# Stick-breaking attention: values summed by parts, with a multiply-add scan and one sigmoid per tile

## The diff under test

With S[s] the product of (1 - beta) over the keys from s on, a[s] = S[s+1] - S[s], and the sum of a[s] v[s] can be regrouped as a sum of (a suffix value) times (v[s] - v[s-1]). The scan now computes r[s] = r[s+1] * (1 - beta[s]) + beta[s], from the right and starting at 0, which is 1 - S[s]. Only sigmoid(z) is taken; 1 - beta is made on GpSimd; the scan's result is what TensorE transposes, and it multiplies `v_diff`, made once from v by a copy shifted by one token and a subtraction. All copies into `aT` are on ScalarE, over three PSUM banks instead of two. The first half of `xT` is loaded by SyncE, after `v_diff` is made.

```diff
+        rest_early = at(180, "rest_early", [P, 2, SEQ])
+        rest_late = at(172, "rest_late", [P, 2, SEQ])
...
-        BETAS = 5
+        BETAS = RESTS = 4
...
-            return [(turns_before[m] + n, TURN_BANKS[(turns_before[m] + n) % 2], 4 * n, min(4 * n + 4, i + 1))
+            return [(turns_before[m] + n, TURN_BANKS[(turns_before[m] + n) % 3], 4 * n, min(4 * n + 4, i + 1))
...
# SyncE
             stack_load(2)
             stack_load(3)
+            sp.wait_ge(a_free, A_PROJ)
+            sp.wait_ge(s_pads, 6)
+            sp.dma_start(v_diff[1:P, :, :], v_all[0:P - 1, :, :]).then_inc(s_shift, 16)
+            sp.dma_start(v_diff[0:1, 1:TC, :], v_all[P - 1:P, 0:TC - 1, :]).then_inc(s_shift, 16)
             sp.dma_start(xT[:, :, tok(1)], ...).then_inc(s_x_in[HT], 16)
+            sp.wait_ge(s_vdiff, TC)
+            for n in range(HT):
+                sp.dma_start(xT[:, 2 * n:2 * n + 2, tok(0)], ...).then_inc(s_x_in[n], 16)
             for h in range(4, HEADS):
                 stack_load(h)
...
# GpSimd
+            pool.memset(v_diff[0:1, 0, :], 0.0).then_inc(s_pads, 1)
...
             for m in range(M):
                 n = (tile_at(m)[1] + 1) * P
-                pool.wait_ge(s_sig, 2 * (m + 1))
-                pool.wait_ge(s_scan, m + 1)
-                pool.tensor_tensor(beta[m % BETAS][:, 0:n - 1], beta[m % BETAS][:, 0:n - 1], rest[:, m % 3, 1:n],
-                                   ALU.mult).then_inc(s_a, 1)
+                b = beta[m % BETAS]
+                pool.wait_ge(s_sig, m + 1)
+                if m == 2:
+                    for slot in range(2):
+                        pool.wait_ge(s_spill[slot], 64 * NQ)
+                if m >= RESTS:
+                    pool.wait_ge(s_aT_ps, turns_before[m - RESTS + 1])
+                pool.tensor_scalar(rest[m % RESTS][:, 0:n], b[:, 0:n], -1.0, 1.0, ALU.mult,
+                                   ALU.add).then_inc(s_rest, 1)
+                if m < TC:
+                    if m == 0:
+                        pool.wait_ge(s_shift, 32)
+                    pool.tensor_tensor(v_diff[:, m, :], v_all[:, m, :], v_diff[:, m, :],
+                                       ALU.subtract).then_inc(s_vdiff, 1)
...
# TensorE: scores waits for one sigmoid per tile, turn(m) for the scan, values(w, part) for s_vdiff too
-                        mm = pe.matmul(o[:, lo:], v_all[:, j, hp * P + 64 * g:hp * P + 64 * (g + 1)],
+                        mm = pe.matmul(o[:, lo:], v_diff[:, j, hp * P + 64 * g:hp * P + 64 * (g + 1)],
...
# ScalarE
-                    if s >= 3:
-                        act.wait_ge(s_a, s - 2)
-                    act.activation(rest[:, s % 3, 0:n], z, ACT.Sigmoid, scale=-SB_SCALE).then_inc(s_sig, 1)
+                    if s >= BETAS:
+                        act.wait_ge(s_scan, s - BETAS + 1)
+                    act.activation(beta[s % BETAS][:, 0:n], z, ACT.Sigmoid, scale=SB_SCALE).then_inc(s_sig, 1)
...
-                        if by_dve(m, first):
-                            continue
...
-                    if w == W - 1:
-                        for n in range(HT):
-                            act.dma_start(xT[:, 2 * n:2 * n + 2, tok(0)], ...).then_inc(s_x_in[n], 16)
...
# VectorE
-                dve.wait_ge(s_sig, 2 * m + 1)
-                dve.tensor_tensor_scan(r[:, ::-1], r[:, ::-1], ps[:, STILL_BANK, 0:1].broadcast_to([P, n]), 1.0,
-                                       ALU.mult, ALU.bypass).then_inc(s_scan, 1)
+                dve.wait_ge(s_rest, m + 1)
+                dve.tensor_tensor_scan(r[:, ::-1], r[:, ::-1], b[:, ::-1], 0.0, ALU.mult, ALU.add).then_inc(s_scan, 1)
```

More of the change, by code:

```diff
@@ L154, in layer_program @@
         r3 = laid(204,
-                    [("beta", [P, 4, SEQ], F32)],
+                    [("v_diff", [P, TC, HALF], F32)],
                     [("mk_hi", [P, DC, MEM], F32R), ("mk_lo", [P, DC, MEM], F32R)])
         r4 = laid(32,
-                    [("rest", [P, 3, SEQ], F32),
+                    [("beta", [P, 3, SEQ], F32),
                      ("aT", [P, AT_BLOCKS, 2 * P], F32)],
@@ L215, in layer_program @@
         pool_lo = [a_lo_t[half][:, c, :] for half in range(2) for c in range(QC)]
-        rest, aT = r4["rest"], r4["aT"]
-        BETAS = 5
-        beta = [*(r3["beta"][:, n, :] for n in range(4)), beta_last[:]]
+        aT, v_diff = r4["aT"], r3["v_diff"]
+        BETAS = RESTS = 4
+        beta = [*(r4["beta"][:, n, :] for n in range(3)), beta_last[:]]
+        rest = [*(rest_early[:, n, :] for n in range(2)), *(rest_late[:, n, :] for n in range(2))]
         mv_hi, mv_lo, prob, pT_hi, pT_lo = r4["mv_hi"], r4["mv_lo"], r4["prob"], r4["pT_hi"], r4["pT_lo"]
@@ L494, in layer_program @@
         s_stack = [[sem(f"s_stack{n}{g}") for g in range(2)] for n in range(2)]
[L495 to L498, removed]
+        s_z, s_sig, s_rest, s_scan = sem("s_z"), sem("s_sig"), sem("s_rest"), sem("s_scan")
+        s_shift, s_vdiff = sem("s_shift"), sem("s_vdiff")
+        s_aT_ps, s_aT = sem("s_aT_ps"), sem("s_aT")
         s_o, s_o_hi, s_o_free = sem("s_o"), sem("s_o_hi"), sem("s_o_free")
@@ L508, in layer_program @@
             sem("s_memT_ps"), sem("s_memT_tmp"), sem("s_memT_hi"), sem("s_memT"))
-        s_S, s_mx, s_nmx, s_exp, s_rinv, s_prob = (
-            sem("s_S"), sem("s_mx"), sem("s_nmx"), sem("s_exp"), sem("s_rinv"), sem("s_prob"))
+        s_S, s_mx, s_exp, s_rinv, s_prob = sem("s_S"), sem("s_mx"), sem("s_exp"), sem("s_rinv"), sem("s_prob")
         s_pT_ps, s_pT_hi, s_pT = sem("s_pT_ps"), sem("s_pT_hi"), sem("s_pT")
@@ L691, in layer_program @@
         assert all(end <= 4 for _, end in z_bank)
-        STILL_BANK = a_bank[A_PROJ + 4]
-        TURN_BANKS = [b for b in (4, 5, 6) if b != STILL_BANK]
-        assert STILL_BANK != 7
+        TURN_BANKS = (4, 5, 6)
         def turns(m):
             i = tile_at(m)[1]
-            return [(turns_before[m] + n, TURN_BANKS[(turns_before[m] + n) % 2], 4 * n, min(4 * n + 4, i + 1))
+            return [(turns_before[m] + n, TURN_BANKS[(turns_before[m] + n) % 3], 4 * n, min(4 * n + 4, i + 1))
                     for n in range(i // 4 + 1)]
[L702 to L714, removed]
-            if by_dve(m, first):
-                return s_aT_dve, copied(m, True)
-            return s_aT, sum(not by_dve(k, f) for k, f in turn_of[:nth + 1])
         def aT_part(buf, m, lo_, hi_):
@@ L914, in _ @@
             stack_load(3)
+            sp.wait_ge(a_free, A_PROJ)
+            sp.wait_ge(s_pads, 6)
+            sp.dma_start(v_diff[1:P, :, :], v_all[0:P - 1, :, :]).then_inc(s_shift, 16)
+            sp.dma_start(v_diff[0:1, 1:TC, :], v_all[P - 1:P, 0:TC - 1, :]).then_inc(s_shift, 16)
             sp.dma_start(xT[:, :, tok(1)], x_spill.rearrange("(c p) t -> p c t", p=P)[:, :, tok(1)]
                          ).then_inc(s_x_in[HT], 16)
+            sp.wait_ge(s_vdiff, TC)
+            for n in range(HT):
+                sp.dma_start(xT[:, 2 * n:2 * n + 2, tok(0)],
+                             x_spill.rearrange("(c p) t -> p c t", p=P)[:, 2 * n:2 * n + 2, tok(0)]
+                             ).then_inc(s_x_in[n], 16)
             for h in range(4, HEADS):
@@ L1103, in _ @@
                     q_left_sum(i + 1, 3)
+            pool.wait_ge(p1_done, q_product(NQ - 1, 5))
+            pool.memset(v_diff[0:1, 0, :], 0.0).then_inc(s_pads, 1)
             for k in range(QC, PLACES):
@@ L1465, in scores @@
                 if z_free_after[m]:
-                    pe.wait_ge(s_sig, 2 * z_free_after[m])
+                    pe.wait_ge(s_sig, z_free_after[m])
                 n = (i + 1) * P
@@ L1478, in turn @@
             def turn(m):
-                pe.wait_ge(s_a, m + 1)
+                pe.wait_ge(s_scan, m + 1)
                 for nth, bank, first, end in turns(m):
-                    if nth >= 2:
-                        pe.wait_ge(*turned(nth - 2))
+                    if nth >= 3:
+                        pe.wait_ge(s_aT, nth - 2)
                     for j in range(first, end):
                         mm = pe.transpose(ps[:, bank, (j - first) * P:(j - first + 1) * P],
-                                          beta[m % BETAS][:, j * P:(j + 1) * P], ident[:])
+                                          rest[m % RESTS][:, j * P:(j + 1) * P], ident[:])
                     mm.then_inc(s_aT_ps, 1)
@@ L1492, in values @@
                 hp, b = group_at(w)
+                n = 2 * b + 2
                 if part == 0:
-                    pe.wait_ge(s_aT, copied(4 * w + 3, False))
-                    if b >= 2:
-                        pe.wait_ge(s_aT_dve, copied(4 * w + 3, True))
+                    pe.wait_ge(s_vdiff, n)
+                    pe.wait_ge(s_aT, turns_before[4 * w + 4])
                     if w:
                         pe.wait_ge(s_o_free, w)
-                n = 2 * b + 2
                 for j in range(part * n // 2, (part + 1) * n // 2):
@@ L1559, in _ @@
             pe.wait_ge(s_pads, 5)
-            pe.wait_ge(s_ident_r, 1)
```

(35 more changed lines are left out.)

## The computation

```
def stick_breaking_attention(q, k, v):
    # A[t,s] = beta[t,s] * prod_{s<j<t} (1 - beta[t,j]), s < t
    for i in range(S // Q_BLOCK):                  # blocks of 128 queries
        z = einsum("bhqd,bhkd->bhqk", q_blk, k_pre) * Dh ** -0.5
        strict = k_pos[None, :] < q_pos[:, None]
        log_rest = where(strict, log_sigmoid(-z), 0.0)
        suffix = cumsum(log_rest, axis=3, reverse=True) - log_rest
        a = where(strict, exp(log_sigmoid(z) + suffix), 0.0)
        outs.append(einsum("bhqk,bhkd->bhqd", a, v_pre))
```

## The kernel as it stood

| what | value |
|---|---|
| median of three runs | 2005.06 us (2004.01 to 2005.24) |
| span of the profiled execution | 2003.4 us |
| TensorE busy, whole span | 1965.0 us, 98% |
| VectorE busy | 1357.2 us, 68% |
| ScalarE busy | 897.8 us, 45% |
| GpSimd busy | 628.6 us, 31% |
| attention stage | from 838.3 us (first sigmoid) to 980.4 us (last copy of its output) |

### Its profile

One profiled execution on the slowest core, in us unless ns is written; L12 is line 12 of the kernel. 1 busy time (PEld: TensorE's weight loads), 2 busy tenths in 40 slices (PEclk: granted clock), 3 DMA queues, 4 the chain that ended last, 5 costly groups with the idle time before them and its releaser, 6 DMA issues.

```text
span 2003.4 us, 25305 instructions
## 1 busy us (share of the span) xinstructions
PE 1965.0 (98%) x9321; PEld 1618.8 (81%) x9321; DVE 1357.2 (68%) x1833; ACT 897.8 (45%) x1596; POOL 628.6 (31%) x460
## 2 busy tenths in 40 slices
PE   7999999999999999999999999999999999999998
PEld 6888888887887788766788888888888888878887
DVE  7765565559799755688555655568656556579897
ACT  6534434433445434688534344444443343434444
POOL 1354554530002344565221000220646455410001
PEclk9999999999999999999999999999999999999999
DMA  4223223235501113753334322141332222275102
GB/s 158 74 74 95 84 74 96 84 137 194 195 1 63 69 43 107 216 150 97 95 116 136 106 74 63 53 116 39 88 90 77 87 85 74 74 257 174 63 1 85
DMA packets 221251, 198.55 MB, mean 99 GB/s; under 512 B 7708, under 2 KB 172104, under 8 KB 221128
## 3 DMA queue, kind: packets, MB, share of 16 engines
q1 hardware_dynamic: 219952, 194.80, 31.4%
q10 hardware_dynamic: 1176, 2.12, 0.3%
HBM read 157.05 MB, written 39.85 MB: 98 GB/s over the span
## 4 chain that ended last, share of the span: by engine, by line
PE 60%; DVE 5%; ACT 2%; issue 1%; POOL 0%; ACTq 0%; DVEq 0%; POOLq 0%
PE ps L1135 18%; PE ps L1137 18%; PE ps L1136 18%; PE ps L1504 1%; PE ps L1485 1%; DVE wb_lo L2188 1%; DVE rest L2666 1%; PE ps L1471 1%; DVE sr_lo L2188 1%; ACT act_hi L1656 0%; ACT wb_hi L1656 0%; ACT beta L2069 0%; PE ps L1475 0%; PE ps L1622 0%; ACT rest L2053 0%
## 5 line engine op out<-in xcount | busy, mean ns | idle before, releaser
L2188 DVE TENSOR_TENSOR w_lo<-st,w_hi 128x512 fp32r<-128x512 f32 x160 | 175.0, 1095 | 177.8 <-ACT w_hi L1656 177.5
L1135 PE MATMUL ps<-T_hi,w_lo 128*128 128x512 f32 x640 | 249.5, 390 | 0.6 <-issue 0.4
L1137 PE MATMUL ps<-T_hi,w_hi 128*128 128x512 f32 x640 | 249.0, 389 | 0.0
L1136 PE MATMUL ps<-T_lo,w_hi 128*128 128x512 f32 x640 | 249.0, 389 | 0.0
L1135 PE MATMUL ps<-tr_hi,sr_lo 128*128 128x512 f32 x616 | 242.0, 393 | 3.9 <-DVE tr_lo L2188 3.2
L1136 PE MATMUL ps<-tr_lo,sr_hi 128*128 128x512 f32 x616 | 239.9, 389 | 0.0
L1137 PE MATMUL ps<-tr_hi,sr_hi 128*128 128x512 f32 x616 | 239.8, 389 | 0.0
L1135 PE MATMUL ps<-B_hi,w_lo 128*128 128x512 f32 x576 | 226.1, 393 | 3.6 <-DVE B_lo L2188 2.7
L1136 PE MATMUL ps<-B_lo,w_hi 128*128 128x512 f32 x576 | 225.1, 391 | 0.0
L1137 PE MATMUL ps<-B_hi,w_hi 128*128 128x512 f32 x576 | 225.0, 391 | 0.0
L1135 PE MATMUL ps<-act_hi,wb_lo 128*128 128x512 f32 x384 | 152.5, 397 | 2.0 <-DVE wb_lo L2188 1.9
(11 more groups left out here) (328 smaller groups left out, 4309.8 us busy)
## 6 DMA issues: line engine op xcount, KB each, us to landing
gate_raw<-in_ffn_w_gate SPq DMA_DIRECT2D x44, 512.0 KB, 5.3
up_raw<-in_ffn_w_up SPq DMA_DIRECT2D x44, 512.0 KB, 5.2
h_spill<-up_s SPq DMA_DIRECT2D x66, 256.0 KB, 2.0
piece_A<-in_ffn_w_down SPq DMA_DIRECT2D x32, 512.0 KB, 4.4
piece_B<-h_spill SPq DMA_DIRECT2D x32, 512.0 KB, 7.4
wb_raw<-in_w_out SPq DMA_DIRECT2D x16, 512.0 KB, 3.7
wb_raw<-in_mem_w_kv SPq DMA_DIRECT2D x16, 512.0 KB, 3.8
wb_raw<-in_mem_w_q SPq DMA_DIRECT2D x16, 512.0 KB, 3.7
```

The source lines that it names most:

```text
L1135: pe.matmul(to, w_lo, m_hi, start=first, stop=False, skip_group_check=joins)
L1136: pe.matmul(to, w_hi, m_lo, start=False, stop=False, skip_group_check=joins)
L1137: return pe.matmul(to, w_hi, m_hi, start=False, stop=last, skip_group_check=joins)
L2188: return dve.tensor_tensor(to, value, plain(hi), ALU.subtract)
```

## Forecast, written ahead of the run

TensorE was taken to bound the attention stage and nearly all the rest. Terms: +22 us pause, +2 clock, -6 waits won back, -1.5 issues, summed as +16 us, giving 2021 us, range 2010 to 2030.

## Timing with the edit

Run time went up by 6.4%.

The kernel with the change took 2132.92 us (median of 4 runs, 2132.29 to 2133.20), and the kernel before, beside it, 2004.76 us: a ratio of 1.0639, with a 95% interval of 1.0624 to 1.0654. It is slower by 128 us. The profiled execution had a span of 2131.2 us.

A forecast was written before the change was run, and what follows sets the result against it.

The forecast's parts named there:

- GpSimd stops in program order at the shifted copy, and the pipeline with it: Attention start: GpSimd makes the first complement, then waits for the copy before tile 1's; TensorE stands about 847 to 870 us.
- The copy lands at 866 to 869 us, since a transfer of the same size in the same place took 15.2 us: Attention start: the 2 MB copy, priced by a 2 MB transfer issued at 851.7 us, lands at 866 to 869 us.
- The pause costs 22 us, since TensorE can work ahead, and +2 us for the clock: Attention start: TensorE makes scores of tiles 1 to 4 and a first transpose, then stands 22 us; clock fall estimated +2.
- GpSimd's load stays about the same, and neither VectorE nor ScalarE is the bound: Attention stage: complement replaces same-size multiply, 2.0 us per wide tile, plus eight 1.3 us subtractions; ScalarE swaps 43 for 16.5 us.
- 6 us of waits are won back, and 1.5 us of transfer issues leave the end: Attention stage: third bank relaxes TensorE's waits for aT copies, -6 us; four ScalarE issues before the first output copy go, -1.5.

## Review

### Why the direction was right and the size wrong

The kernel took 2132.9 us where 2021 us (2010 to 2030) had been forecast, 128 us more than before. The main cause of the 128 us is one DMA. The copy of v shifted by one token was issued over 127 partitions, and one DMA engine carried it alone, at about 25 GB/s, while GpSimd, and behind it every engine, waited 105.1 us. Two measured steps account for that wait: cutting the copy into 112 and 15 partitions took 74.9 us off (2132.9 to 2058.1 us, the wait from 105.1 to 29.9 us), and leaving it out took off another 29.8 us (to 2028.2 us). The second cause is worth about 21 us: GpSimd's complement (1 - beta) and VectorE's scan took turns.

The DMA view of the kernel with the change, in forty slices from 860 to 930 us:

```profile
DMA  1000000000000000000000000000000000000000
GB/s 29 25 26 26 25 26 26 26 25 26 26 25 26 26 26 25 26 26 25 26 26 26 25 26 26 25 26 26 26 25 26 26 25 26 26 26 25 26 26 25
```

The DMA share there is 0.07, and one engine of 16 is 1/16 = 0.0625. The copy has 127 x 8 x 2 KB = 2.08 MB, and at 25.5 GB/s that is 82 us. The slow stretch runs from 860 us to the end of GpSimd's wait at 945.8 us, 86 us; the first 19 us of the wait, from 840.7 us, went by while the transfers ahead of the copy ran. The Trainium skill, in "DMA: Bandwidth & Descriptors", section "Why a DMA increments its semaphore by 16 and not by 1", states that the number of DMA engines is the largest number up to 16 that divides the slowest dimension of both sides, and that 127 partitions therefore get one. By that rule 112 partitions get 16 and 15 get 15, and this case's runs agree: for 127 a DMA share of 0.07 and 105.1 us of waiting; for 112 and 15 a share of 1.03 to 1.07 from 850 to 870 us, with other transfers beside them, and 29.9 us.

Step by step:

- **GpSimd stops in program order at the shifted copy, and the pipeline with it.** This was right. VectorE's longest wait for GpSimd was 105.3 us, GpSimd's own for the copy 105.1 us.
- **The copy lands at 866 to 869 us, since a transfer of the same size in the same place took 15.2 us.** This is the step that failed, by some 77 us (945.8 us). The landing was priced by the load of the residual. Bytes (2032 against 2048 KB), piece size and place in the queue were all but the same; the number of partitions was not, 127 against 128, nor was the source, SBUF against DRAM. The partitions decided it: cut into 112 and 15 partitions, from the same source, the copy ended GpSimd's wait at 870.5 us, close to what was forecast. Even so that kernel took 2058.1 us, above the range of 2010 to 2030 us, so this step alone does not explain the miss.
- **The pause costs 22 us, since TensorE can work ahead, and +2 us for the clock.** Mis-sized: about 30 us, even with the copy in two parts. TensorE was to work ahead until 847 us and go on at 870 us. With the copy in two parts it stopped at 843.5 us and went on at 876.2 us. It had not reached its first transpose by then: in its program that stands behind a wait for the last results of the projection before to be taken out of PSUM, which VectorE does only behind its third scan, and that scan stood behind GpSimd. GpSimd waited 29.9 us, and leaving the copy out saved 29.8 us, of which up to 1.9 us can be the cheaper additions that then took the place of the subtractions: next to nothing was hidden by working ahead. In the kernel as changed TensorE's granted clock was 0.50 during the pause and 0.60 in the window in which work began again, yet each shortening of the wait moved the time by its own length within 0.4 us, so no separate price of the clock in the pause shows.
- **GpSimd's load stays about the same, and neither VectorE nor ScalarE is the bound.** This failed too, and the sum had no term for it. The prediction priced each instruction alone and did not ask which of them can run side by side. Before the change the scan read one operand from SBUF and one from PSUM; now it reads two from SBUF. Without the shifted copy, but with everything else, the kernel took 2028.2 us. With one operand of the scan back in PSUM it took 2006.6 us; with the complement on ScalarE instead of GpSimd, 2008.3 us. Either edit alone removes 20 to 22 us.

  For half of the tiles (the buffers `rest_early`) GpSimd's complements took 47.6 us in the first of these kernels and 21.5 us with the PSUM operand, and the scans 46.9 and 41.7 us. That GpSimd's load came out near the forecast is luck: the complements of all tiles took 81.9 us in the kernel as changed, against 76.8 us for the multiplies before, but only 43.0 us with the PSUM operand, since a wide one costs 1.05 us when nothing blocks it and not the 2.0 us of the forecast.

  Part of the 20 to 22 us probably came through TensorE's clock: from 900 to 980 us it was granted 0.83 to 0.96 in windows of 20 us, with TensorE busy 15.9 to 18.4 us of each, where the kernel with the PSUM operand had 1.00, and TensorE's busy time over the whole span, for the same 9321 matmuls, was 1972.7 against 1963.3 us. What share of the time that makes was not isolated.

  The Trainium skill speaks of such turns in "SBUF — State Buffer", section "SBUF: two separate sides": a VectorE instruction with two SBUF inputs and a GpSimd instruction that reads SBUF hold a shared pair of ports exclusively, whichever starts first, and the other blocks. The trace agrees: a complement of 1024 columns takes 1.05 us beside a scan with a PSUM operand, and 2.58 us when it starts 0.28 us into one with two SBUF operands, ending 0.84 us after that scan.
- **6 us of waits are won back, and 1.5 us of transfer issues leave the end.** Not seen. Without the copy, and with the turns ended by the PSUM operand or by the complement on ScalarE, the time was 1.8 and 3.4 us above the kernel before (the first is not clear of the noise: a ratio of 0.9999 to 1.0017). The last output copy of the attention started at 984.0 and 984.8 us in their profiles, against 980.4 us before, so the stage itself was no shorter. TensorE was then busy 25.0 of 25 us from 985 to 1010 us, against 23.8 us before, which gave some of that back. Where the rest of the expected gain went was not isolated: in the kernel with the PSUM operand GpSimd still waited 34.9 us for transposes to free the ring of four buffers, and whether a deeper ring would pay was not tried.

In sum: 74.9 us for the copy on one DMA engine, 29.8 us for waiting for it even when spread, 20 to 22 us for the turns of GpSimd and VectorE, and 2 to 3 us for the rest. The direction was right for the reason given, a pause at the start.

### What to carry to other kernels

Before pricing a DMA by another of the same size, compare the number of partitions: a shift by one makes 127 of 128, and cutting it into 112 and 15 cost one more issue and gave back 75 us. When an operand moves from PSUM to SBUF, ask what runs beside the instruction: two instructions on different engines can each keep their price alone and still run one after the other. A wait placed in the program order of an engine that feeds every tile stops the whole pipeline, so a one-time preparation is better placed ahead of the loop or on an engine outside the chain; neither was tried here. Before the change TensorE first multiplied with v at 853.0 us, so a `v_diff` whose copy lands at 870 us would still have been late (an estimate).

### What the runs showed of the hardware that was not expected

- A copy over 127 partitions ran at 25 to 26 GB/s with a DMA share of 0.07; one over 112 partitions and one over 15, with the same bytes together, let their waiter go 75.2 us earlier.
- The issue of a 14 KB copy right behind the copy over 127 partitions took 80.47 us on SyncE's queue, and 0.82 us behind the two spread ones. The load of `xT`, next in that queue, was issued at 934.1 us instead of 855.1 us.
- VectorE's scan with two SBUF operands and GpSimd's complement took turns (a complement of 1024 columns took 1.04 us when it started first and 2.58 us when it started second), while beside the scan with a PSUM operand it took 1.05 us though it started second.
- The scan costs the same with multiply alone and a PSUM operand (2.27 us at 1024 columns) as with multiply-add and two SBUF operands when GpSimd is quiet (2.29 us).
